# Output, cross and second-FFN weights as one stream through 27 places, squares of two norms added on GpSimd

**Profiler page.** How to read it: one execution, slowest core, us unless ns; L and a number is a source line. 1 busy time by engine, 2 the same in 40 slices (tenths; PEclk the granted TensorE clock), 3 DMA queues, 4 the chain that set the end, 5 groups by cost and what they waited for, 6 DMA issues and landing times.

```text
span 1158.3 us, 21395 instructions; the slowest of 8 cores (1136.8 to 1158.3 us)
## 1 busy us (share of the span) xinstructions
PE 1111.6 (96%) x8799; PEld 1074.5 (93%) x8799; DVE 592.5 (51%) x1350; ACT 403.7 (35%) x867; POOL 480.4 (41%) x355
## 2 busy tenths in 40 slices
PE   5899999999999999999999999789999998899997
PEld 5899999999999999999899999789868888799997
DVE  5666253435453544545887887881478612222201
ACT  4842312333334333334433342633543232220001
POOL 2167434767687686768797783020010000000000
PEclk8988888999999999999999999899999999999999
DMA  7111111233414333346444511338084339969992
GB/s 211 36 37 39 54 38 37 92 102 101 113 62 138 83 101 92 106 114 195 155 129 136 167 45 60 87 115 219 1 255 150 92 87 253 241 177 242 242 332 91
DMA packets 168243, 145.59 MB, mean 126 GB/s; under 512 B 4840, under 2 KB 148781, under 8 KB 166866
## 3 DMA queue, kind: packets, MB, share of 16 engines
q1 hardware_dynamic: 167553, 139.42, 42.4%
q0 software_dynamic: 448, 4.72, 1.2%
q10 hardware_dynamic: 146, 0.09, 0.0%
HBM read 127.42 MB, written 15.87 MB: 124 GB/s over the span
## 4 chain that ended last, share of the span: by engine, by line
PE 83%; DVE 5%; DMA 3%; ACT 2%; POOL 1%; issue 1%; SPq 1%; DVEq 0%; POOLq 0%; ACTq 0%
PE ps L903 11%; PE ps L898 11%; PE ps L902 11%; PE ps L2196 7%; PE ps L1765 5%; PE ps L993 4%; PE ps L997 4%; PE ps L996 4%; PE ps L2209 3%; PE ps L1859 3%; PE ps L1855 2%; PE ps L937 2%; PE ps L942 2%; PE ps L941 2%; DVE h_lo L470 1%; PE ps L1915 1%
## 5 line engine op out<-in xcount | busy, mean ns | idle before, releaser
L903 PE MATMUL ps<-op_hi_S,home_lo 128*128 128x258 f32 x640 | 183.4, 287 | 0.0
L898 PE MATMUL ps<-op_hi_S,home_hi 128*128 128x258 f32 x640 | 182.9, 286 | 0.0
L902 PE MATMUL ps<-op_lo_S,home_hi 128*128 128x258 f32 x640 | 182.6, 285 | 0.0
L898 PE MATMUL ps<-op_hi_A,home_hi 128*128 128x258 f32 x480 | 137.5, 286 | 0.3 <-DVE ps L1229 0.3
L903 PE MATMUL ps<-op_hi_A,home_lo 128*128 128x258 f32 x480 | 137.6, 287 | 0.0
L902 PE MATMUL ps<-op_lo_A,home_hi 128*128 128x258 f32 x480 | 137.3, 286 | 0.0
L1229 DVE TENSOR_TENSOR ps<-st_copy,ps 128x258 f32<-128x258 f32 x98 | 40.9, 429 | 166.3 <-PE ps L903 144.8
L898 PEld LDWEIGHTS ps<-op_hi_S,home_hi 128*128 128x128 f32 x640 | 124.1, 194 | 0.0
L903 PEld LDWEIGHTS ps<-op_hi_S,home_lo 128*128 128x128 f32 x640 | 123.9, 194 | 0.0
L902 PEld LDWEIGHTS ps<-op_lo_S,home_hi 128*128 128x128 f32 x640 | 123.9, 194 | 0.0
L1334 POOL TENSOR_TENSOR home_lo<-home_v,home_hi 128x512 fp32r<-128x512 f32 x80 | 106.0, 1337 | 35.0 <-ACT home_hi L1008 35.0
(11 more groups left out here) (424 smaller groups left out, 2649.4 us busy)
## 6 DMA issues: line engine op xcount, KB each, us to landing
g_v<-g_keep SPq DMA_DIRECT2D x28, 516.0 KB, 4.6
f_raw<-in_ffn_w_gate SPq DMA_DIRECT2D x22, 512.0 KB, 4.3
f_raw<-in_ffn_w_up SPq DMA_DIRECT2D x22, 512.0 KB, 4.9
ring_b<-in_ffn_w_gate SPq DMA_DIRECT2D x22, 512.0 KB, 8.4
ring_b<-in_ffn_w_up SPq DMA_DIRECT2D x22, 512.0 KB, 8.3
ring_b<-in_ffn_w_down SPq DMA_DIRECT2D x22, 512.0 KB, 11.9
g_keep<-st SPq DMA_DIRECT2D x8, 1290.0 KB, 7.3
f_raw<-in_ffn_w_down SPq DMA_DIRECT2D x14, 512.0 KB, 4.7
```

The source lines that it names most:

```text
L898: mm = pe.matmul(out, w, xhi[:, k, q], start=self.STARTS[unit] and k == 0, stop=False, skip_group_check=True)
L902: pe.matmul(out, w, xlo[:, k, q], start=False, stop=False, skip_group_check=True)
L903: mm = pe.matmul(out, lo, xhi[:, k, q], start=False, stop=self.STOPS[unit] and k == KH - 1, skip_group_check=True)
```

**Old kernel.**

| | before |
|---|---|
| median of 3 runs | 1147.25 us (1144.89 to 1149.07) |
| span of the profiled execution, slowest core (core 5) | 1158.3 us |
| spans of the 8 cores in it | 1136.8 to 1158.3 us |
| PE busy | 1111.6 us (96%) |
| DVE, ACT, POOL busy | 592.5, 403.7, 480.4 us |
| chain that ended last | PE 83%, DVE 5%, DMA 3% |
| DMA busy share in the page's last 11 slices (29 us each), in tenths | 8 4 3 3 9 9 6 9 9 9 2 |
| GB/s in the same slices | 255, 150, 92, 87, 253, 241, 177, 242, 242, 332, 91 |

**Computes.**

```python
x = x + 0.5 * swiglu_ffn(x, ffn1_norm, ...)
mix = concat([mla_o, conv_o]);          x = x + mix @ w_out          # 1024 x 1024
mk, mv = rmsnorm(mem, mem_norm) @ w_mk, rmsnorm(mem, mem_norm) @ w_mv
q = rmsnorm(x, cross_norm) @ w_cq                                    # 1024 x 1024
p = softmax(q @ mk.T * MEM_SCALE)                                    # 4 heads, 256 memory tokens
x = x + (p @ mv) @ w_co                                              # 1024 x 1024
h = rmsnorm(x, ffn2_norm)
x = x + 0.5 * (silu(h @ w_gate) * (h @ w_up)) @ w_down               # 1024 x 2816, 1024 x 2816, 2816 x 1024
y = rmsnorm(x, final_norm)
```

**Patch.** One stream, `OwnStream`, holds all 90 units of the output, query, cross, gate, up and down weights. Its 27 places are used once each; after that 23 of them (all but numbers 1 to 4) go round. An output, query or cross unit is now 2 planes of 512 columns (half of the output blocks), a gate or up unit 4 planes of 256 columns (two chunks), a down unit is as before. So four blocks (two for gate and up) are open at once and end in the half's last unit. The loads start during the memory products, and the stores of mk and mv go from SyncE to ScalarE's queue. GpSimd adds the eight planes of squares of two norms into the first plane, and TensorE does one sum with ones for each. `x_normed(0)` moves up on VectorE, the PSUM banks are dealt anew, and the last unit signals each output block.

```diff
+class OwnStream:
+
+    ONCE = range(1, 5)
+
+    def __init__(self, homes, landed, before, freed):
+        self.homes, self.landed, self.before, self.freed = homes, landed, before, freed
+        self.sharing = [16 * sum(x is y for y in landed) for x in landed]
+        self.kept = [i for i in range(len(homes)) if i not in self.ONCE]
+
+    def turn(self, n):
+        if n < len(self.homes):
+            return n, 0
+        m, i = divmod(n - len(self.homes), len(self.kept))
+        return self.kept[i], m + 1
+
+    def held_by(self, n):
+        home, turn = self.turn(n)
+        return home if turn == 1 else n - len(self.kept)
+
+    def home(self, n):
+        return self.homes[self.turn(n)[0]]
+
+    def load(self, eng, n, view, src):
+        home, turn = self.turn(n)
+        if turn:
+            eng.wait_ge(*self.freed(self.held_by(n)))
+        eng.dma_start(view(self.homes[home]), src).then_inc(self.landed[home], 16)
+
+    def known(self, pe, n):
+        home, turn = self.turn(n)
+        pe.wait_ge(self.landed[home], 16 * (self.before[home]) + self.sharing[home] * (turn + 1))
...
-        sq_own = at("sq_own", [P, KC, W], MIDDLE + 4 * FF_CHUNKS * W)
-        assert 4 * FF_CHUNKS * W + 4 * KC * W <= 16 * SEQ
+        sq_own = at("sq_own", [P, KC, W], rest + 61440)
+        assert 4 * FF_CHUNKS * W <= 16 * SEQ and rest + 61440 + 4 * KC * W <= h_end
         xp = at("xp", [P, 2, 512], PA)
         xpt = at("xpt", [P, 2, 512], PA + 4096)
         oc = at("oc", [P, KC, W], PA + 8192)
@@ -402,8 +435,9 @@
         cp_t = at("cp_t", [P, 2, P], PA + 13568)
         rs_c = at("rs_c", [P, W], PA + 14592)
 
-        ring_b = [at("ring_b%d" % n, [P, 1024], rest + 4096 * n) for n in range(12)]
-        assert rest + 65536 <= h_end
+        late_homes = [at("late_home%d" % n, [P, 1024], rest + 4096 * n) for n in range(15)]
+        early_homes = [at("early_home%d" % n, [P, 1024], MIDDLE + 4096 * n) for n in range(4)]
+        spare_homes = [at("spare_home%d" % n, [P, 1024], raw_off + 4096 * (3 + n)) for n in range(3)]
...
+        def own_unit(n):
+            if n < N_OUT:
+                stage, r = divmod(n, OUT_UNITS)
+                half, q = divmod(r, 4)
+                k0 = 2 * PLANE_PAIRS[stage][q]
+                w = a[("w_out", "w_cq", "w_co")[stage]][0].rearrange("(k p) f -> p k f", p=P)
+                return (lambda home: home[:, :].rearrange("p (k f) -> p k f", k=2)), w[:, k0:k0 + 2, half * 512:half * 512 + 512]
+            if n < N_OUT + N_GU:
+                pair, j = divmod(n - N_OUT, 4)
+                w = a["ffn2_w_up" if j % 2 else "ffn2_w_gate"][0].rearrange("(k p) f -> p k f", p=P)
+                return (lambda home: home[:, :].rearrange("p (k f) -> p k f", k=4)), w[:, j // 2 * 4:j // 2 * 4 + 4, pair * 256:pair * 256 + 256]
+            c = n - N_OUT - N_GU
             return whole, a["ffn2_w_down"][0, c * P:(c + 1) * P, :]
+
+        def own_freed(n):
+            if n < N_OUT:
+                group, q = divmod(n, 4)
+                return (own_used, 3 * group + q + 1) if q < 3 else (own_mm, 4 * group + 4)
+            if n < N_OUT + N_GU:
+                pair, j = divmod(n - N_OUT, 4)
+                return (own_used, N_OUT // 4 * 3 + 2 * pair + j + 1) if j < 2 else (ff_mm, 4 * pair + 2 * (j - 1))
+            return own_used, N_OUT // 4 * 3 + N_GU // 2 + n - N_OUT - N_GU + 1
+
+        own_homes = [spare_homes[1], *early_homes, *ring_a[0:2], *late_homes, *ring_a[2:5], spare_homes[0], spare_homes[2]]
+        own_landed, own_before = [None] * len(own_homes), [0] * len(own_homes)
+        for n, at_home in enumerate((5, 6, 22, 23, 24)):
+            own_landed[at_home], own_before[at_home] = ring1.landed[n], R_OUT // len(ring_a)
+        for n, together in enumerate([(0,), (1, 2), (3, 4), *((7 + 2 * i, 8 + 2 * i) for i in range(7)), (21,), (25, 26)]):
+            for at_home in together:
+                own_landed[at_home] = sem("own_in%d" % n)
+        own = OwnStream(own_homes, own_landed, own_before, own_freed)
...
-        OUT_BANK = (2, 3, 4, 6, 7)
-        OUTS_HELD = len(OUT_BANK)
+        OUT_BANK = (0, 1, 4, 6, 2, 3, 7, 0) + (1, 4, 6, 2, 3, 7, 4, 6) + (2, 3, 4, 6, 7, 0, 1, 2)
+        CK_BANK, XT_BANK, XD_BANK = (0, 3), (2, 4), 3
+        GATE_BANK, UP_BANK = ((3, 4), (0, 1)), ((6, 7), (2, 5))
+        FIRST_DOWNS = [(0, 1, 2, 5), (3, 4, 6, 7)]
...
-            for n in range(R_MK + 8, R_OUT + 4):
+            sp.wait_ge(wkt_pe, 4)
+            own.load(sp, 0, *own_unit(0))
+            for n in range(R_MK + 8, R_OUT):
                 ring1.load(sp, n, *ring1_unit(n))
-            sp.wait_ge(mk_taken, 2 * KC)
-            sp.dma_start(o["mv"], mv_n[0:MEM_OWN, 0, :]).then_inc(mkv_stored, 16)
-            sp.wait_ge(mko_act, 2)
-            sp.dma_start(o["mk"], mk_out[:, :]).then_inc(mkv_stored, 16)
-            for n in range(R_OUT + 4, R_CQ):
-                ring1.load(sp, n, *ring1_unit(n))
-
-            sp.wait_ge(d_dve, 11)
-            sp.wait_ge(d_dve, 12)
-            for n in range(2 * KC):
-                ring1.load(sp, R_CQ + n, *ring1_unit(R_CQ + n))
-                if n < len(ring_b):
-                    ring2.load(sp, n, *ring2_unit(n))
-            for n in range(len(ring_b), N_GU + FF_CHUNKS):
-                ring2.load(sp, n, *ring2_unit(n))
+                if n == R_MK + 10:
+                    sp.wait_ge(pv_mm, N_HEADS // 2)
+                if R_MK + 10 <= n < R_MK + 14:
+                    own.load(sp, n - R_MK - 9, *own_unit(n - R_MK - 9))
+            for n in range(5, 7):
+                sp.wait_ge(ring1.used, R_OUT + n - 9)
+                own.load(sp, n, *own_unit(n))
+            sp.wait_ge(d_pe, 7)
+            for n in range(7, 22):
+                own.load(sp, n, *own_unit(n))
+            for n in range(22, 25):
+                sp.wait_ge(ring1.used, R_OUT + n - 24)
+                own.load(sp, n, *own_unit(n))
+            sp.wait_ge(state_pe, 3)
+            sp.wait_ge(cvs, 4 * CONV_WIDTH)
+            own.load(sp, 25, *own_unit(25))
+            sp.wait_ge(d_pe, 9)
+            for n in range(26, N_OUT + N_GU + FF_CHUNKS):
+                own.load(sp, n, *own_unit(n))
...
+            def squares_added(nth):
+                for k in range(1, KC):
+                    pool.wait_ge(sq_done, KC * nth + k + 1)
+                    if k > 1:
+                        pool.wait_ge(sq_added, (KC - 1) * nth + k - 1)
+                    pool.tensor_tensor(sq_own[:, 0, :], sq_own[:, 0, :], sq_own[:, k, :], ALU.add).then_inc(sq_added, 1)
+
+            for nth in range(2):
+                squares_added(nth)
...
-            def gained_product(n, waits):
-                bank = OUT_BANK[n % OUTS_HELD]
-                def rhs(k):
-                    return (mix_in if n < KC else hg if n < 2 * KC else oc)[:, k, :]
-                own_product(R_OUT + n, bank, rhs, W, waits)
-
-            def norm_sum(nth, k, src):
-                pe.wait_ge(sq_done, KC * nth + k + 1)
-                mm = pe.matmul(ps[:, 5, 0:W], ones, src[:, k, :], start=(k == 0), stop=(k == KC - 1))
-                if k == KC - 1:
-                    mm.then_inc(nsum_mm, 1)
-
-            pe.wait_ge(d_dve, 12)
-            pe.wait_ge(heads_done, 2)
-            pe.wait_ge(ln_mean, 10)
-            pe.wait_ge(mk_taken, 2 * KC)
-            pe.wait_ge(mko_act, 2)
-            for n in range(KC):
-                gained_product(n, [(own_added, n - OUTS_HELD + 1)] if n >= OUTS_HELD else [])
-                if n >= 2:
-                    norm_sum(0, n - 2, sq_own)
+            def out_unit(n, rhs, waits=None, planes_known=None):
+                stage, r = divmod(n, OUT_UNITS)
+                half, q = divmod(r, 4)
+                own.known(pe, n)
+                for e in range(4):
+                    m = 8 * stage + 4 * half + e
+                    if q == 0:
+                        for s, value in waits(e):
+                            pe.wait_ge(s, value)
+                    for i in range(2):
+                        k = 2 * PLANE_PAIRS[stage][q] + i
+                        if planes_known:
+                            pe.wait_ge(*planes_known(k))
+                        mm = pe.matmul(ps[:, OUT_BANK[m], 0:W], own.home(n)[:, i * 512 + e * P:i * 512 + (e + 1) * P], rhs(k),
+                                       start=(q == 0 and i == 0), stop=(q == 3 and i == 1))
+                    if q == 3:
+                        mm.then_inc(own_mm, 1)
+                if q < 3:
+                    mm.then_inc(own_used, 1)
+
+            def norm_sum(nth):
+                pe.wait_ge(sq_added, (KC - 1) * (nth + 1))
+                pe.matmul(ps[:, 5, 0:W], ones, sq_own[:, 0, :], start=True, stop=True).then_inc(nsum_mm, 1)
+
+            def mixed_known(k):
+                return (ln_mean, 7 + k - 4) if k >= 4 else (d_dve, 12)
+
+            pe.wait_ge(d_dve, 7)
+            pe.wait_ge(ln_mean, 6)
+            pe.wait_ge(mko_act, 1)
```

(192 more changed lines are left out.)

**After the run.** The edit saved 1.8% of the run time.

The changed kernel takes 1126.72 us (median of 4 runs, 1126.55 to 1126.82) against 1147.07 us before (4 runs, 1144.89 to 1149.07): a ratio of 0.9822, 95% interval 0.9810 to 0.9834, and 20.35 us less.

A forecast was written before the change was run, and what follows sets the result against it. TensorE was taken to bound the kernel from the memory products to the end; 10.9 + 0.8 + 3.1 + 1.6 = 16.4 us, less about 1 us given back, made 15.4 us: 1132 us, range 1127 to 1139 us.

The forecast's parts named there:

- Waits and half clock: Query and cross products: 6.9 us of TensorE waits for weights and 4.0 us of half clock go, 10.9 us in all.
- About 1 us given back at the stage borders: Stage borders: finishing four blocks together and GpSimd's chain of adds give back about 1 us of the 16.4 us sum.
- Fourteen fewer pairs of matmuls with ones: Norms: sixteen pairs become two, each delaying the next product by 0.22 us, so 3.1 us are saved.
- The last additions starting with the first block of the last unit: End of the kernel: additions start at the last unit's first block instead of its last, seven blocks of 0.225 us, 1.6 us.
- No wait for the last memory eviction: Before the first output product: 0.8 us go, since the first half's products no longer wait for that eviction.
- The way to slower, a queue without lead: Single in-order queue: 2.17 us a unit against 1.8 us of products, 66 FFN units lack 24 us, about 1156 us; slower 0.03.
- starts early: Weight stream: loads start during memory and decode work, with DMA engines at three to four tenths; no size of its own.
- wider rows: Weight stream: rows of 1 to 2 KB instead of 512 B, named toward the 10.9 us; no size of its own.

**Why the prediction was right in kind and too small in size.**

The main cause of the 20.35 us: in the kernel before, the query product's weights took turns on one queue with FFN weights that were used only 50 to 67 us after their issue, so TensorE starved and then ran at half clock. With nothing but the query units put ahead of the FFN units, the old kernel's output, query and attention stretch fell from 57.89 to 45.57 us, by 12.3 us, on the same five places and 512 B rows. That kernel lost 4.1 us of it again in the cross and in the gate and up products; the changed kernel, with one stream in order of need through 27 places, has no wait for weights in these products. How much of these 4.1 us the order keeps and how much the places keep is open.

The forecast, 1132 us with 1127 to 1139 us as its range, named the right losses and put the gain at 15.4 us. Two of its terms were mis-sized, each by about 2 us: the waits with their half clock, and what comes back at the stage borders.

- **Waits and half clock, forecast at 10.9 us: the step that failed, by its size.** They cost 12.8 us: 12.3 us in the query stage (median core) and about 0.5 us in the cross product (median 17.07 us, against 16.61 us on core 3, where it waits for no weights). The sum took 6.9 us of waits and 4.0 us of slow products from the slowest core of the profile. On that same core the loss was 13.1 us: the query product with attention took 40.39 us, against 28.87 us in the old kernel with the query units first, and the cross product 18.23 us against 16.61. The waits were 6.9 us of it, as forecast, so the miss lies in what follows a wait: 6.2 us and not 4.0. The products are not all that runs slow. The scores behind them took 3.16 us instead of 1.89, and every interrupted product restarts late. The slow rows of that core (32 matmuls take 3.76 us at full clock):

```profile
979.88 6.87 PE L1765 MATMUL ps<-hg,ring_a 128*128 128x132 f32 x32 [3.17 <-DMA ring_a<-in_w_cq]
991.42 2.52 PE L1765 MATMUL ps<-hg,ring_a 128*128 128x132 f32 x16 [2.02 <-DMA ring_a<-in_w_cq]
993.73 3.16 PE L2103 MATMUL ps<-mk_t,qc 128*128 128x256 f32 x8
```

A wait put into the changed kernel confirmed the coupling: 4.3 us of waiting cost 7.4 us, and 7.65 us cost 10.65 us, with the granted clock at 0.73 to 0.81 in the windows around the second. The Trainium skill, "TensorE: Matmul & The Clock Gate", section "HAM oscillation — how this bites in real kernels", describes the same pattern, DMA waits between bursts of matmuls that send the clock down to its lower level; this trace agrees (16 matmuls took 3.89 us behind the wait of 7.65 us, instead of 1.96).

- **About 1 us given back at the stage borders, by finishing four blocks together and by the chain of adds: wrong by about 2 us.** Nothing was given back. On the contrary, two small waits that the forecast left out went away, 0.6 us for the first gained activations of the FFN and 0.4 us for the scaled queries. By the code, half of the planes are ready early; no run isolates it.
- **Fourteen fewer pairs of matmuls with ones, forecast at 3.1 us: right.** With the sums back on TensorE alone, the changed kernel's stages grew by 3.16 us. GpSimd's seven adds took 0.46 us each and were done 5.0 us and 3.3 us before the two sums were asked for.
- **The last additions starting with the first block of the last unit, forecast at 1.6 us: right.** The down product and the end together shrank by 1.64 us. No run isolated it.
- **No wait for the last memory eviction, forecast at 0.8 us: right.** The stretch ahead of the output product shrank by 0.95 us.
- **The way to slower, a queue without lead: it did not happen.** The forecast took 2.17 us for a unit, from the old kernel's 242 GB/s, and put the shortage at 24 us; the new stream moved at 293 GB/s in the gate and up products, which is 1.79 us a unit against 1.80 us of products. With its rows narrowed to 512 B alone, at 259 GB/s, the lead still covered the difference. Only when its start was held back by about 24 us as well did the gate and up products go short, 85.7 us instead of 79.4; all stretches together lost 7.5 us.
- **Why "starts early" and "wider rows" looked like causes.** Both were named in the forecast as reasons for the gain, where the order did most of the work in the query stage. Each could be undone alone and the stages stayed whole (held start: at most 1.2 us; narrow rows: 0.0 us). They stand in for each other as a reserve. The number of places was not varied, so its share is open.

About 0.5 us of the 20.0 us in the stages is spread over restarts and not attributed, and another 0.4 us between stages and device time lies within the scatter of the kernel before.

**What to carry to other kernels.**

A busy DMA and a waiting engine together can mean that the wrong bytes are being moved: before making transfers wider or earlier, look in the queue's timeline at what stands between the transfers that are waited for, and order one stream by the time of need. Price a wait with everything that runs slow behind it, not with the products alone, and with the late restarts: here 6.9 us of waits cost 13.1 us. Sums over partitions by a matmul with ones cost TensorE in full where it is the bound, so let an idle engine add first.

**What the runs showed of the hardware.**

- A wait cost more than itself, and the extra did not grow with the wait. One wait of 4.3 to 7.7 us, put into the same place on 8 cores, cost 2.0 to 3.2 us on top: the next 16 matmuls ran at half speed on all of them (3.75 to 3.89 us instead of 1.96), and the 8 transposes behind took 1.04 to 1.92 us. In the kernel before, waits of 5.8 to 8.3 us in three to five pieces cost 3.3 to 5.7 us on top, and the core with the shortest waits paid the most.
- In windows with the DMA engines 0.92 or more busy, rows of 512 B moved at 237 to 259 GB/s (512 KB in 2.0 to 2.2 us) and rows of 1 to 2 KB at 277 to 330 GB/s (1.6 to 1.9 us). The products use a unit every 1.80 us, so narrow rows eat up the lead and wide ones mostly do not. The Trainium skill, "DMA: Bandwidth & Descriptors", section "Why small descriptors are slow (HBM only)", gives a fixed cost per packet and per descriptor as the reason; the direction agrees here (127,283 packets against 172,500), while no run here separates the two costs.
- With no load to wait for, the eight cores go through a stretch of 126 us within 0.01 us of each other; in the query stage of the kernel before, where they waited for loads, they lay 3 us apart (38.3 to 41.4 us).
